# A trunk step of attention, gated MLP and feed-forward: three row norms summed as two parts, attention's first transfers reordered, feed-forward parts of 8, 7 and 7

**Trace summary.** One profiled execution on the slowest core, in us unless ns is written; L12 is line 12 of the kernel. 1 busy time (PEld: TensorE's weight loads), 2 busy tenths in 40 slices (PEclk: granted clock), 3 DMA queues, 4 the chain that ended last, 5 costly groups with the idle time before them and its releaser, 6 DMA issues.

```text
span 1601.5 us, 23138 instructions
## 1 busy us (share of the span) xinstructions
PE 1579.9 (99%) x9558; PEld 1454.0 (91%) x9558; DVE 1054.2 (66%) x1689; ACT 625.2 (39%) x949; POOL 164.3 (10%) x269
## 2 busy tenths in 40 slices
PE   9999899999999999999999999999999999999998
PEld 9589667999999999999999899999999999999997
DVE  5499877557773777367758446567753777367754
ACT  6478456434331333133444443333331333133441
POOL 1000100121100111001202100121100110010200
PEclk9999999999999999999999999999999999999999
DMA  6202760121232122211321313212222123121321
GB/s 228 83 28 75 296 238 28 53 79 57 76 106 69 63 80 80 79 53 66 119 89 53 128 45 107 100 55 79 79 80 79 53 80 101 60 77 59 107 89 50
DMA packets 28280, 141.23 MB, mean 88 GB/s; under 512 B 3488, under 2 KB 7200, under 8 KB 15504
## 3 DMA queue, kind: packets, MB, share of 16 engines
q1 hardware_dynamic: 26384, 131.61, 24.0%
q10 hardware_dynamic: 1024, 5.35, 0.9%
q0 software_dynamic: 768, 2.81, 0.5%
HBM read 134.19 MB, written 5.43 MB: 87 GB/s over the span
## 4 chain that ended last, share of the span: by engine, by line
PE 91%; DVE 5%; issue 2%; ACT 1%; DMA 1%; SPq 0%; ACTq 0%; DVEq 0%
PE psum L755 19%; PE psum L753 15%; PE psum L756 15%; PE psum L754 14%; PE psum L757 10%; PE psum L829 5%; PE psum L850 3%; PE psum L932 2%; DVE stat L1483 1%; PE psum L674 1%; PE psum L704 1%; PE psum L886 1%; DVE score_p L1614 1%; PE psum L654 1%; PE psum L613 1%
## 5 line engine op out<-in xcount | busy, mean ns | idle before, releaser
L1534 DVE TENSOR_TENSOR w_lo<-w_raw,w_hi 128x2048 fp32r<-128x2048 f32 (+1 forms) x101 | 227.3, 2250 | 97.2 <-ACT w_hi L1191 97.0
L755 PE MATMUL psum<-a_two,w_hi 128*128 128x512 f32 x720 | 281.8, 391 | 0.0
L1191 ACT ACTIVATE w_hi<-w_raw 128x2048 fp32r<-128x2048 f32 (+2 forms) x102 | 189.8, 1860 | 176.6 <-PE psum L757 165.3
L755 PE MATMUL psum<-g_two,w_hi 128*128 128x512 f32 x656 | 257.2, 392 | 0.0
L753 PE MATMUL psum<-a_two,w_hi 128*128 128x384 f32 x720 | 246.4, 342 | 1.6 <-DVE xT L1740 0.7
L756 PE MATMUL psum<-a_two,w_lo 128*128 128x384 f32 x720 | 243.0, 337 | 0.0
L754 PE MATMUL psum<-a_two,w_hi 128*128 128x384 f32 x720 | 241.9, 336 | 0.0
L753 PE MATMUL psum<-g_two,w_hi 128*128 128x384 f32 x656 | 222.0, 338 | 1.1 <-DVE xT L1740 0.7
L756 PE MATMUL psum<-g_two,w_lo 128*128 128x384 f32 x656 | 221.3, 337 | 0.0
L754 PE MATMUL psum<-g_two,w_hi 128*128 128x384 f32 x656 | 220.7, 336 | 0.0
L757 PE MATMUL psum<-a_two,w_lo 128*128 128x256 f32 x720 | 202.3, 281 | 0.0
(11 more groups left out here) (251 smaller groups left out, 2656.6 us busy)
## 6 DMA issues: line engine op xcount, KB each, us to landing
w_raw<-in_weights SPq DMA_DIRECT2D x89, 1024.0 KB, 4.8
key_b<-in_keyT SPq DMA_DIRECT2D x8, 1024.0 KB, 9.5
w_raw<-in_weights SPq DMA_DIRECT2D x8, 768.0 KB, 4.3
val_b<-in_val ACTq DMA_DIRECT2D x5, 1024.0 KB, 6.2
w_raw<-in_weights SPq DMA_DIRECT2D x9, 512.0 KB, 4.5
val_b<-in_val SPq DMA_DIRECT2D x3, 1024.0 KB, 11.0
xT<-in_xT SPq DMA_DIRECT2D x2, 1280.0 KB, 7.0
out_yT<-xT SPq DMA_DIRECT2D x8, 320.0 KB, 2.2
```

Source lines behind the costliest of these rows:

```text
L755: pe.matmul(both, w_h, x[:, :, SPLIT:T], start=first, stop=False, skip_group_check=True)
L1191: act.activation(w_hi(u)[:, 0:n], w_raw[u % 2][:, 0:n], ACT.Copy).then_inc(w_hi_ready, 1)
L1534: dve.tensor_tensor(w_lo(u)[:, 0:n], w_raw[u % 2][:, 0:n], f32(w_hi(u)[:, 0:n]), ALU.subtract)\
```

**Timings so far.**

| | before |
|---|---|
| measured, median of 3 | 1604.36 us (1602.86 to 1604.37) |
| profiled execution | 1603.25 us, span 1601.5 us |
| TensorE (PE) busy | 1579.9 us, 99% |
| VectorE (DVE) busy | 1054.2 us, 66% |
| ScalarE (ACT) busy | 625.2 us, 39% |
| GpSimd (POOL) busy | 164.3 us, 10% |
| granted TensorE clock | 0.997 |
| chain that ended last | PE 91%, DVE 5%, issue 2%, ACT 1%, DMA 1% |

**Reference program.**

```python
def rms_norm(x, g):
    y = x * lax.rsqrt(jnp.mean(x * x, axis=-1, keepdims=True) + EPS)
    return y * g

def sparse_attend(q, qi, wi, q_pos, k, v, ki, k_sel):
    s = einsum('bqhd,bkd->bqhk', qi, ki) * IDX_DIM ** -0.5
    score = einsum('bqhk,bqh->bqk', relu(s), wi * N_IDX_HEADS ** -0.5)
    score = where(admissible, score, NEG_INF)
    _, idx = lax.top_k(score, k_sel)          # 128 keys (prompt), 256 (samples)
    ...                                       # softmax attention over the gathered keys

def gmlp_mixer(h, w_in, v_g, w_s, b_s, w_out):
    z = gelu(h @ w_in)
    u, v = z[..., :D_GM], rms_norm(z[..., D_GM:], v_g)
    mixed = einsum('gts,bnsgd->bntgd', tril(w_s), v) + b_s
    return (u * mixed) @ w_out

def conv_ffn(h, past, w_up, conv_w, conv_b, w_down):
    a = h @ w_up                              # 1024 -> 2 * 2816
    c = conv_b + sum(conv_w[j] * shifted(a, j) for j in range(3))
    return (silu(c[..., :D_FF]) * c[..., D_FF:]) @ w_down

def ple_add(h, p, g, w_gate, w_proj):
    return h + sigmoid(rms_norm(h, g) @ w_gate) * (p @ w_proj)

# each layer: x += mixer(rms_norm(x)); x += conv_ffn(rms_norm(x)); x = ple_add(x, p, ...)
```

**Modification.** Five edits. Three of the five row norms (the gated addition of both layers, the mixer of layer 1) split the summed squares into a high part, by ScalarE, and a remainder, by VectorE, and sum the partitions with two products each in the fast float32 form instead of one in plain float32. The first unit's product does all five token tiles in one loop over the input chunks; before, the fifth came behind the loop. Attention's transfers give the keys of sample 1 ahead of the values of sample 0, the first score no longer waits for the value tile's last copy, and the values' store is issued behind the sample keys; the value unit's fifth tile goes to a bank of its own. In the last key unit the count of scores above the threshold comes ahead of the wait for the head norms. The feed-forward's parts are 8, 7 and 7.

```diff
@@ -38,7 +38,7 @@
 DI = 64
 FF = 2816
 FC = FF // P
-PARTS = (8, 8, 6)
+PARTS = (8, 7, 7)
 PC = 2
 WU = 256
 SPLIT = 384
...
@@ -429,6 +436,10 @@
             return s - 1 if s < S1 else max(s - 3, S1 - 1)
+        def tile_bank(u, t):
+
+            return 3 if (u, t) == (V, 4) else t // 2
+
         def after_projection(eng):
             eng.wait_ge(free_act, n_free_act[LAST["qkv"], 1])
...
@@ -518,9 +529,9 @@
                     sp.wait_ge(logits, n_logits[smp[b - KV]])
                 if b:
                     sp.dma_start(key_b[key_of(b)][:, :, 0:PAST], keyT_in[b]).then_inc(s_key[key_of(b)], 16)
-                if b < KV:
-                    sp.dma_start(val_b[b][:, 0:8, :], val_in[b]).then_inc(s_val[b], 16)
-                    sp.dma_start(val_b[b][0:TQ, 8, :], vtok[TQ * b:TQ * b + TQ, TT - 1, :]).then_inc(s_val[b], 16)
+                for v in (b - 1, b) if b == KV - 1 else (b - 1,) if 0 < b < KV else ():
+                    sp.dma_start(val_b[v][:, 0:8, :], val_in[v]).then_inc(s_val[v], 16)
+                    sp.dma_start(val_b[v][0:TQ, 8, :], vtok[TQ * v:TQ * v + TQ, TT - 1, :]).then_inc(s_val[v], 16)
             sp.wait_ge(logits, n_logits[smp[NB - 1]])
             for n0 in (0, KC // 2):
                 sp.dma_start(xT[:, n0:n0 + KC // 2, :], xT_in[:, n0:n0 + KC // 2, :]).then_inc(s_xr, 16)
...
@@ -639,7 +650,6 @@
         def attention_pe(pe, open_output):
-            pe.wait_ge(free_act, n_free_act[LAST["qkv"], 1])
             pe.wait_ge(turned_out, len(n_turned_out))
             def scores(s):
...
@@ -718,6 +728,7 @@
                 pe.transpose(psum[:, 6 + s % 2, P:2 * P], o_row[s % 2][:, :], ident[:, :]).then_inc(o_turned, 1)
             scores(0)
+            pe.wait_ge(free_act, n_free_act[LAST["qkv"], 1])
             for s in range(NA + 3):
                 if s < S1 and att[s][0] == "s" and s >= 2:
                     weigh(s - 2)
...
@@ -812,18 +823,20 @@
                             if u == 0 and k == KC // 2:
                                 lower_part(pe, 0)
                             ready(k)
-                            for t in tiles:
+                            for t in range(TT):
                                 out = psum[:, t // 2, WU * (t % 2):WU * (t % 2) + w]
                                 for n, (x, ww) in enumerate(((hi, wh), (hi, wl), (lo, wh))):
                                     last = pe.matmul(out, x[:, k, P * t:P * t + P], ww[:, k, :],
                                                      start=(k == 0 and n == 0 and t % 2 == 0),
-                                                     stop=(k == KC - 1 and n == 2 and t % 2 == 1),
+                                                     stop=(k == KC - 1 and n == 2 and (t % 2 == 1 or t == TT - 1)),
                                                      skip_group_check=True)
-                        last.then_inc(product, 1)
-                        extra(u, j)
-                        continue
+                                if k == KC - 1 and t >= TT - 2:
+                                    last.then_inc(product, 1)
+                        extra(u, 0)
+                        extra(u, 1)
+                        return
                     for t in tiles:
-                        out = psum[:, 2 * j + t % 4 // 2, WU * (t % 2):WU * (t % 2) + w]
+                        out = psum[:, tile_bank(u, t), WU * (t % 2):WU * (t % 2) + w]
                         for k in range(KC):
                             for n, (x, ww) in enumerate(((hi, wh), (hi, wl), (lo, wh))):
                                 last = pe.matmul(out, x[:, k, P * t:P * t + P], ww[:, k, :],
...
@@ -935,10 +948,18 @@
             def row_stats(norm):
-                pe.wait_ge(summed, n_summed[norm, KC - 1])
+                if norm in split_norms:
+                    pe.wait_ge(sum_lo_ready, n_sum_lo_ready[norm])
+                else:
+                    pe.wait_ge(summed, n_summed[norm, KC - 1])
                 for i in range(2):
-                    last = pe.matmul(psum[:, 6 + i, 0:T // 2], ones[:, :], square_sum[:, i * T // 2:(i + 1) * T // 2],
-                                     start=True, stop=True)
+                    if norm not in split_norms:
+                        last = pe.matmul(psum[:, 6 + i, 0:T // 2], ones[:, :], square_sum[:, i * T // 2:(i + 1) * T // 2],
+                                         start=True, stop=True)
+                        continue
+                    for n, part in enumerate((sum_hi, sum_lo)):
+                        last = pe.matmul(psum[:, 6 + i, 0:T // 2], ones_r[:, :],
+                                         part[:, i * T // 2:(i + 1) * T // 2], start=(n == 0), stop=(n == 1))
                 last.then_inc(row_sum, 1)
             def col_stats(norm):
...
@@ -1200,6 +1222,11 @@
                     act.wait_ge(summed, n_summed[norm_keys[k - 2]])
                 act.activation(square[:, k % 2, :], xT[:, n, :], ACT.Square).then_inc(squared, 1)
+            def upper_sum(norm):
+
+                act.wait_ge(summed, n_summed[norm, KC - 1])
+                act.activation(sum_hi, square_sum[:, :], ACT.Copy).then_inc(sum_hi_ready, 1)
+
             def root_row(norm):
                 act.wait_ge(row_sum, n_row_sum[norm])
                 act.activation(rms[:, :].rearrange("p (a t) -> p a t", a=2), psum[:, 6:8, 0:T // 2], ACT.Sqrt,
...
@@ -1226,6 +1253,7 @@
                 square_x("mix0", n)
             act.wait_ge(s_const_pool, 2)
             act.wait_ge(s_const, 16 * 4)
+            act.activation(ones_r[:, :], ones[:, :], ACT.Copy)
             act.activation(ident_b[:, :], ident[:, :], ACT.Copy).then_inc(s_const, 16)
             def head_squares(i, tiles):
...
@@ -1395,6 +1423,7 @@
                 take_proj(0)
                 take_proj(1)
                 split_hi(FIRST[f"ple{l}"] + 1)
+                upper_sum(f"ple{l}")
                 for n in range(2, KC):
                     take_proj(n)
                 root_row(f"ple{l}")
...
@@ -1550,6 +1579,11 @@
                 link(dve.tensor_tensor(rcol[:, 3, :], rcol[:, 3, :], rcol[:, 0, :], ALU.mult))
                 link(dve.tensor_scalar(rcol[:, 3, :], rcol[:, 3, :], -0.5, 1.5, ALU.mult, ALU.add))
                 dve.tensor_tensor(rcol[:, 4, :], rcol[:, 2, :], rcol[:, 3, :], ALU.mult).then_inc(col_inv, 1)
+
+            def lower_sum(norm):
+
+                dve.wait_ge(sum_hi_ready, n_sum_hi_ready[norm])
+                dve.tensor_tensor(sum_lo, square_sum[:, :], f32(sum_hi), ALU.subtract).then_inc(sum_lo_ready, 1)
             def inverse_row(norm):
                 dve.wait_ge(row_rms, n_row_rms[norm])
...
@@ -1664,11 +1698,11 @@
                 zz = z[i % 2]
                 if Q <= i:
                     zh = zz[:, :, :].rearrange("p t (h d) -> p (t h) d", d=P)
+                    if i == KU:
+                        count_above()
                     dve.wait_ge(head_rms, n_head_rms[i])
                     dve.reciprocal(hstat[:, 2, :], hstat[:, 1, :]).then_inc(head_inv, 1)
-                    search(dve, link, range(left - 1, left - 1 - late, -1))
                     if i == KU:
-                        count_above()
                         dve.wait_ge(head_inv, n_head_inv[i])
                         for n in range(2 * TT):
                             last = dve.scalar_tensor_tensor(out=zh[:, n, :], in0=zh[:, n, :], scalar=hstat[:, 2, n:n + 1],
...
@@ -1676,6 +1710,7 @@
                         link(last)
                         rotate(zz, 2, P, 16, 0).then_inc(z_done, 1)
                         return
+                    search(dve, link, range(left - 1, left - 1 - late, -1))
                     dve.wait_ge(head_normed, n_head_normed[i])
                     if i == Q:
                         dve.wait_ge(rope_q_ready, 4)
...
@@ -1747,6 +1782,7 @@
                     operand_lo("ffn0", n, g_hi, g_lo, xT[:, n, :], 1)
             for l in range(2):
                 if l:
+                    lower_sum("mix1")
                     for i in range(4):
                         if i == 1:
                             inverse_col("mix1")
...
@@ -1837,6 +1873,7 @@
                             for n in (2 * i, 2 * i + 1):
                                 operand_lo(f"ple{l}", n, up_hi[l], up_lo[l], xT[:, n, :], 2 if l == 0 else 5)
                 split_lo(FIRST[f"ple{l}"] + 1)
+                lower_sum(f"ple{l}")
                 inverse_row(f"ple{l}")
                 for i in range(4):
                     u = FIRST[f"ple{l}"] + 1 + i
...
@@ -1930,20 +1967,20 @@
             pool.wait_ge(z_done, n_z_done[KU])
             pool.dma_start(k_out[0:TP].rearrange("(t p) c -> p t c", p=P), z[KU % 2][:, 0:4, :]).then_inc(s_kout, 16)
             pool.dma_start(k_out[TP:T], z[KU % 2][:, 4, :]).then_inc(s_kout, 16)
+
             def new_key(b):
                 pool.tensor_copy(key_b[key_of(b)][:, :, PAST:KEYS], kT[:, :, TP + TQ * b:TP + TQ * b + TQ]).then_inc(key_new, 1)
```

(21 more changed lines are left out.)

**Effect.** The kernel now needs 0.52% less time.

| | before | after |
|---|---|---|
| measured, median | 1604.36 us (1602.86 to 1604.67, 4 runs) | 1595.25 us (1594.47 to 1596.02, 4 runs) |
| ratio after to before | | 0.9948 (95% interval 0.9935 to 0.9961) |
| profiled execution | 1603.25 us, span 1601.5 us | 1594.47 us, span 1592.7 us |
| TensorE busy | 1579.9 us | 1575.2 us |

The kernel is 9.1 us faster by the medians and 8.8 us by the two traces.

The account below looks back on a forecast made before the run. The prediction took TensorE to set the time almost everywhere; five terms summed to 6.5 us, less a sixth for what a next wait gives back, leaving 5.4 us and a forecast of 1599.0 us, range 1595.5 to 1602.0.

Parts of the forecast that it names:

- Attention's transfers: Start of attention: the 2.2 us wait ahead of sample scores, read as sample 1's keys behind sample 0's values, goes; 2 us.
- The feed-forward's parts: Short last part's down units: a part of 7 ends TensorE's 0.7 us wait in each layer; 1.4 us for both.
- The row norms: Three row norms: fast products take 0.6 us instead of 1.08, the split running beside other TensorE products; 1.5 us in all.
- The first unit: Kernel's start: five-tile loop fills 1.8 us of input waits, but the third unit awaits the copy freeing tiles; 0.6 us.
- the count: Last key unit: the 1.31 us count, moved ahead of the head norms' wait, frees about 1 us at the first score.
- The deduction: Whole kernel: a sixth off the 6.5 us sum for what a next wait gives back, leaving 5.4 us.
- The delays feared as the way to a slower kernel: ScalarE's copy awaiting GpSimd delays the weight split, sample 0's values come late; 2 us each, 1608 us; slower: chance 0.04.

**Why the prediction was right on the direction and too small.**

**The main cause.** TensorE is busy nearly throughout, and the change ended waits of it in four places and took work from it in one. Three edits made most of the gain: the transfers at the start of attention (3.1 us of the 8.8 by which the traces differ; 3.9 by the medians with both of their edits put back), the parts of the feed-forward (2.5, and 3.2 by the medians when put back) and the row norms (1.2); the earlier count of scores gave 1.0 and the first unit's five-tile loop 0.6. At the start of attention the late store of the values is worth at least as much as the order of keys and values: the kernel took 1597.27 us with the store alone back in its old place, 1596.06 with the order alone back and 1599.18 with both. The kernel went from 1604.36 to 1595.25 us. The other 0.6 us of the traces' difference was the input's arrival, which varied by as much between kernels with the same first instructions, and 0.2 came back in the second mixer, for no cause that the runs show.

**Attention's transfers: right place, too small, and half of the cause left out.** The prediction read a wait of 2.2 us as the second sample's keys queued behind the first sample's values, and gave the new order 2 us. It said nothing of the values' store. The stretch got 3.1 us shorter. With the store alone put back, the stretch to the eighth sample was 2.2 us longer and the kernel 2.0 us by the medians; with the store and the order put back it was 3.8 us, 3.9 by the medians, and the wait ahead of the second sample's score was 3.57 us. With the order alone put back, the one trace is 2.2 us longer too, but it has a clock fall, and most of its 2.2 us are slower products; the kernel's median rose by 0.8 us, which is not clear of the noise. So the order is worth 0.8 us where the store is late, and 1.9 us where it is early (1597.27 us with the store put back, 1599.18 with both), close to the 2 us of the prediction; the store, which the prediction left out, is worth about 2 us behind the new order. How the 3.9 us divide more finely is within the noise. The transfer engines were full there in every trace, at about 0.41 MB per us: the store's 640 KB are 1.6 us of their time and a sample's values of 1,024 KB 2.6 us, as worked out from that rate. Moving the keys ahead shortens the first wait; as long as the store is in the queue, its 1.6 us turn up at a later sample (2.17 us ahead of the fourth sample's score, against 0.9 in the change). The failed step is that a queue was read at one wait, and for one of the transfers in it. The Trainium skill, page "DMA: Bandwidth & Descriptors", section "Issuing engines are not separate DMA queues", says that transfers of different issuing engines run on the same 16 engines and interleave. The runs agree: a store that GpSimd issues delayed keys that SyncE issues.

**The clock: a part of the difference between the traces, not its whole cause.** Around the wait the kernel before ran at a granted clock of 0.50, the lower of the two levels (1.2 of 2.4 GHz), for 6.8 us, and eight products took 3.00 instead of 1.94 us. The fall began 1.4 us ahead of the wait for the keys, so that wait didn't bring it on; an earlier one did stand there: TensorE had been idle for 2.34 us, for ScalarE's probabilities, until 0.9 us ahead of the fall. The trace of the change had no such fall there, behind the same idle time; but the kernel with only the parts put back, whose attention is the same, had one of 3.4 us, with the same idle time ahead of it. Its second sample came 1.0 us later, and its fourth at the same time (22.27 against 22.23 us after the first), since in the change TensorE waits for the fourth sample's keys anyway. When the clock falls is not settled by what these traces show. What it cost was hidden behind the transfers there; in the kernel with the order alone put back, whose fourth sample doesn't wait for keys, some 1.6 us of it were not, as estimated from its rows.

**The feed-forward's parts: right mechanism, mis-sized term.** The prediction took 0.7 us in each layer, TensorE's listed wait for the added output tile. With parts of 8, 8 and 6 put back the two feed-forwards were 1.1 and 1.4 us longer and the kernel 3.2 us by the medians, and the products around the waits show 1.4 us lost in layer 1 and 1.3 in layer 0. The list counts idle time ahead of one instruction; from one product to the next it was 0.99 us for a listed wait of 0.72, where 0.12 is usual, and a second wait, for the last hidden chunk, is listed at 0.2 and lost 0.4 us and 0.1 behind it.

**The row norms: the term held, what it cost ScalarE was left out.** TensorE's part fell from 1.08 to 0.59 us, the 0.5 us forecast. But the prediction said that the split runs while TensorE has other products. In the gated addition of layer 1 the copy of 0.63 us stands on ScalarE ahead of the projected tile that TensorE needs next, and the norm brought only 0.15 us there. In layer 0, with the same steps, the stretch gained 0.55; the 0.4 between the two is not explained by any wait listed there. All three gave 1.2 us, not 1.5. With the norms put back the three stretches returned exactly to the times of before.

**The first unit and the count: right.** The five-tile loop gave 0.6 us by the two traces, as forecast and for the reason given: the third unit waits 0.6 us for the copy that frees the first unit's tiles. No run had it alone put back. The count gave 1.0 us; with it put back the mask ended 1.9 us later and the first sample came 0.9 us later, but the fourth only 0.5.

**The deduction: right in kind, outweighed.** The prediction took a sixth off, about 1.1 us, for what a next wait gives back. Such waits were there: 0.9 us ahead of the fourth sample's keys, which also took back nearly half of the count's gain, and ScalarE's copy ahead of layer 1's projected tile. But the transfers and the parts were under-sized by more, so that the five terms came to 8.4 us, where the prediction had 6.5, and 5.4 after the deduction. The delays feared as the way to a slower kernel were there and cost nothing: ScalarE waited 2.1 us for GpSimd's sum in the second mixer and split the next weights 2.8 us later relative to the products, but TensorE reached that unit only afterwards; and the first sample's values, now behind the next keys, were in time for their weighing.

**What to carry to other kernels.**

A listed wait can be less than what ending it brings, as at both waits of the short part here: read the time from one product to the next around it, and add the slow start behind it. When transfers are at their rate, bytes that aren't needed yet can cost their share of that rate at a later wait, as the store did here, so read the whole stretch, with every transfer in it, and not the first wait alone. Before a difference between two single traces is given to an edit, compare the clock in both, and the times of the runs that weren't traced. And before an off-path copy is called free, look at what stands behind it on its own engine.

**What the runs showed of the hardware that was not expected.**

At the start of attention the granted clock fell to 0.50 for 6.8 us in the traces of the kernel before and with the order put back, for 3.4 us with the store, both edits or the parts put back, and not at all in the change, with the norms put back or with the count put back. Kernels with the same attention were on both sides. The runs without a trace agree: of the kernel with the order put back the traced run had a mean clock of 0.997 and the other four 0.999; of the change the traced run had 0.999 and another 0.997, at 1594.93 us no slower than the median. So a clock fall of some microseconds can differ from run to run of one program, and a difference between two single traces can hold one.

A row norm in plain float32 took 1.08 us of TensorE, and as two parts in the fast form 0.59, though that has as many records (four). The Trainium skill, page "FP8 and Floating Point Precision", section "TensorE Precision Notes", gives true float32 as four passes through the array. As an estimate from that sentence, two fast products in place of four passes would halve the time; the traces show 1.8 times.
